# Gated-DeltaNet scan: each chunk's residual from k S and a subtraction, in place of w

**Profiler page.** The page is one execution under the profiler, slowest core; times in us unless marked ns, Lnnn a source line. Parts: engine busy times, 40 slices in busy tenths (PEclk is TensorE's granted clock), DMA queues, the critical chain, the costliest instruction groups (busy, mean ns, idle before and its releaser), DMA issues.

```text
span 2296.7 us, 29734 instructions
## 1 busy us (share of the span) xinstructions
PE 2088.2 (91%) x10079; PEld 1728.0 (75%) x10079; DVE 1370.2 (60%) x2065; ACT 978.4 (43%) x1312; POOL 150.9 (7%) x106
## 2 busy tenths in 40 slices
PE   2599999999999999999999999998299999999995
PEld 2387787888787887878787887777278888888872
DVE  6534535111637374564646454444689999999985
ACT  2311111222424425252442524322178878887862
POOL 0000000000000000000000000000012222222210
PEclk9999999999999999999999999998599999999997
DMA  5233242222202021120212155833199999999965
GB/s 195 84 100 119 73 128 65 64 75 71 63 19 73 27 61 48 32 58 22 71 28 61 38 171 186 269 117 141 60 352 373 388 383 382 378 379 392 396 272 226
DMA packets 211356, 369.55 MB, mean 161 GB/s; under 512 B 42949, under 2 KB 155382, under 8 KB 185718
## 3 DMA queue, kind: packets, MB, share of 16 engines
q1 hardware_dynamic: 193542, 321.82, 40.1%
q10 hardware_dynamic: 8416, 30.44, 3.5%
q0 software_dynamic: 9360, 16.80, 1.9%
HBM read 337.49 MB, written 48.82 MB: 168 GB/s over the span
## 4 chain that ended last, share of the span: by engine, by line
PE 80%; DVE 12%; ACT 3%; issue 3%; DMA 2%; SPq 1%; DVEq 0%; ACTq 0%; POOLq 0%
PE ps L625 35%; PE ps L2268 15%; PE ps L2306 7%; PE ps L2206 4%; PE ps L2113 2%; DVE ada_b L1285 2%; PE ps L2087 2%; PE ps L2109 2%; PE ps L2254 1%; PE ps L2030 1%; DVE h_tmp L1326 1%; PE ps L2072 1%; DMA ada_b<-in_w_ada_dram 1%; DVE qk L1455 1%; ACT w_hi L585 1%
## 5 line engine op out<-in xcount | busy, mean ns | idle before, releaser
L625 PE MATMUL ps<-h_hi,w_lo 128*128 128x512 f32 x1152 | 469.5, 408 | 2.3 <-DVE prod L1379 1.2
L530 DVE TENSOR_TENSOR mw_lo<-mw_raw,mw_hi 128x2048 fp32r<-128x2048 f32 x192 | 436.9, 2290 | 45.9 <-ACT mw_hi L525 45.9
L625 PE MATMUL ps<-h_hi,w_hi 128*128 128x512 f32 x1152 | 453.7, 394 | 0.0
L625 PE MATMUL ps<-h_lo,w_hi 128*128 128x512 f32 x1152 | 453.3, 394 | 0.0
L525 ACT ACTIVATE mw_hi<-mw_raw 128x2048 fp32r<-128x2048 f32 x192 | 368.1, 1919 | 111.6 <-PE ps L2268 65.3
L590 DVE TENSOR_TENSOR w_lo<-w_raw,w_hi 128x1024 fp32r<-128x1024 f32 x88 | 107.6, 1223 | 261.3 <-ACT w_hi L585 260.4
L625 PEld LDWEIGHTS ps<-h_hi,w_lo 128*128 128x128 f32 x1152 | 220.1, 191 | 46.6 <-issue 3.7
L625 PEld LDWEIGHTS ps<-h_hi,w_hi 128*128 128x128 f32 x1152 | 219.2, 190 | 46.9
L625 PEld LDWEIGHTS ps<-h_lo,w_hi 128*128 128x128 f32 x1152 | 219.9, 191 | 42.5 <-issue 1.9
L2268 PE MATMUL ps<-mw_hi,xT_lo 128*128 128x512 f32 x512 | 204.1, 399 | 6.8 <-DVE mw_lo L530 5.2
L2268 PE MATMUL ps<-mw_hi,xT_hi 128*128 128x512 f32 x512 | 201.1, 393 | 0.0
(11 more groups left out here) (362 smaller groups left out, 3358.1 us busy)
## 6 DMA issues: line engine op xcount, KB each, us to landing
mw_raw<-in_w_dram SPq DMA_DIRECT2D x192, 1024.0 KB, 8.4
w_raw<-in_w_in_dram SPq DMA_DIRECT2D x72, 512.0 KB, 3.9
ada_b<-in_w_ada_dram SPq DMA_DIRECT2D x9, 2048.0 KB, 7.9
y_t<-y_d SPq DMA_DIRECT2D x8, 1024.0 KB, 10.0
ada<-in_w_ada_dram SPq DMA_DIRECT2D x2, 2048.0 KB, 11.4
x_t<-in_x_dram SPq DMA_DIRECT2D x8, 512.0 KB, 3.4
w_raw<-in_w_proj_b_dram SPq DMA_DIRECT2D x8, 512.0 KB, 3.7
merged_b_d<-sc_y ACTq DMA_DIRECT2D x8, 512.0 KB, 2.6
```

The source lines that it names most:

```text
L530: dve.tensor_tensor(mw_lo[off % NSPLIT][:], mw_raw[off % NRAW][:], mw_hi[off % NSPLIT][:], ALU.subtract).then_inc(mw_lo_done, 1)
L625: last = pe.matmul(dst, lhs[:, s, k], rhs[:, k, cols], start=(k == 0 and part == 0), stop=(k == KD - 1 and part == 2))
```

**Old kernel.**

| what | value |
|---|---|
| median of three runs | 2296.72 us |
| the profiled execution's own time | 2298.5 us |
| its span | 2296.7 us |
| PE busy | 2088.2 us (91%) |
| DVE busy | 1370.2 us (60%) |
| ACT busy | 978.4 us (43%) |
| PE busy from 660.70 to 691.00 us, the first head's w products and scan | 30.30 us of 30.30 us |
| PE clock granted in the same stretch | 1.00 |
| v_new copies (L1098) waiting for PE, all heads | 43.7 us, 55 times |
| S updates (L1619) waiting for PE, all heads | 91.0 us, 48 times |

**Task.**

```python
u = jnp.einsum('bhnij,bhnjv->bhniv', t_inv, v * beta)
w = jnp.einsum('bhnij,bhnjk->bhnik', t_inv, k_beta * jnp.exp(g)[..., None])
...
def step(state, inp):
    u_n, w_n, q_n, intra_n, k_n, dec_n = inp
    v_new = u_n - jnp.einsum('bhck,bhkv->bhcv', w_n, state)
    o_n = jnp.einsum('bhck,bhkv->bhcv', q_n, state) + jnp.einsum('bhcs,bhsv->bhcv', intra_n, v_new)
    state = state * dec_n[..., None, None] + jnp.einsum('bhck,bhcv->bhkv', k_n, v_new)
    return state, o_n
```

**Change tried.** k_bg (keys scaled by beta e^g, 8 ScalarE copies a head), the products of k_bg and Y (8 a head) and the negated copies w_neg (2 a head) go. In each step after the first, TensorE multiplies the unscaled keys with S, VectorE forms resid = (k S) scale - v_beta in one instruction, and TensorE multiplies Y with resid; ScalarE's copy of v_new turns the sign. The step's order on TensorE changes, and VectorE's convolution tap stands ahead of the S update instead of behind it. k_sq is k_bg's former second use, the output of the squares.

```diff
@@ ScalarE
-                act.wait_ge(k_root, 6 * h + 6)
-                act.wait_ge(k_dec_done, TT * h + TT)
-                for t in range(TT):
-                    act.activation(k_bg[:, t], ps[:, 4 + t // 4, (t % 4) * P:(t % 4 + 1) * P], ACT.Copy,
-                                   scale=hk[:, K_BG, t:t + 1]).then_inc(k_bg_done, 1)
...
-                for n in range(2):
-                    act.wait_ge(w_mm, 2 * h + n + 1)
-                    act.activation(w_neg[:, 4 * n:4 * n + 4].rearrange("p t i -> p (t i)"), ps[:, 6 + n], ACT.Copy,
-                                   scale=-1.0).then_inc(w_neg_done, 1)
-
                 for t in range(TT):
                     act.wait_ge(vn_mm, TT * h + t + 1)
-                    act.activation(v_new[:, t % 2], ps[:, 2, 0:P], ACT.Copy).then_inc(vn_done, 1)
+                    act.activation(v_new[:, t % 2], ps[:, 6 + t % 2, 0:P], ACT.Copy, scale=(-1.0 if t else 1.0))\
+                       .then_inc(vn_done, 1)
@@ VectorE
                 for t in range(TT):
+                    if t > 0:
+                        if t >= 2:
+                            dve.wait_ge(vn_mm, TT * h + t - 1)
+                        dve.wait_ge(ks_mm, (TT - 1) * h + t)
+                        dve.scalar_tensor_tensor(out=resid[:, t % 2], in0=ps[:, 2, 0:P], scalar=hk[:, K_BG, t:t + 1],
+                                                 in1=v_beta[:, t], op0=ALU.mult, op1=ALU.subtract)\
+                           .then_inc(resid_done, 1)
+                    if t >= 4 and not last:
+                        if t == 4:
+                            dve.wait_ge(bank_free, 2 + 2 * head_tile(h, 3) + 1)
+                        conv_tap(h + 1, 1, 1, qk[:, 1], 0, k_conv, t - 4)
                     if t < TT - 1:
                         dve.wait_ge(ds_mm, (TT - 1) * h + t + 1)
...
-                    if t >= 4 and not last:
-                        if t == 4:
-                            dve.wait_ge(bank_free, 2 + 2 * head_tile(h, 3) + 1)
-                        conv_tap(h + 1, 1, 1, qk[:, 1], 0, k_conv, t - 4)
@@ TensorE
-                for a in range(2):
-                    pe.wait_ge(y_upd, 2 * NL * h + 2 * (NL - 1) + a + 1)
-                    for t in range(4 * a, 4 * a + 4):
-                        last_mm = pe.matmul(ps[:, 6 + a, (t % 4) * P:(t % 4 + 1) * P], k_bg[:, t], Y[:, t],
-                                            start=True, stop=True)
-                    last_mm.then_inc(w_mm, 1)
+                pe.wait_ge(y_upd, 2 * NL * (h + 1))
...
                 for t in range(TT):
-                    if t % 4 == 0:
-                        pe.wait_ge(w_neg_done, 2 * h + t // 4 + 1)
                     o_t = ps[:, 3 + t % 2, 0:P]
-                    last_mm = pe.matmul(ps[:, 2, 0:P], Y[:, t], v_beta[:, t], start=True, stop=(t == 0))
                     if t > 0:
                         pe.wait_ge(s_ready, (TT - 1) * h + t)
-                        last_mm = pe.matmul(ps[:, 2, 0:P], w_neg[:, t], S[:], start=False, stop=True)
-                    last_mm.then_inc(vn_mm, 1)
-                    if t >= 2:
-                        pe.wait_ge(o_copied, past(TT * h + t - 1))
-                    if t > 0:
+                        pe.matmul(ps[:, 2, 0:P], qk[:, 1, t * P:(t + 1) * P], S[:], start=True, stop=True)\
+                          .then_inc(ks_mm, 1)
+                        if t >= 2:
+                            pe.wait_ge(o_copied, past(TT * h + t - 1))
                         pe.matmul(o_t, S[:], q_dec[:, t], start=True, stop=False)
                     filler(2 * t)
+                    if t > 0:
+                        pe.wait_ge(resid_done, (TT - 1) * h + t)
+                    pe.matmul(ps[:, 6 + t % 2, 0:P], Y[:, t], resid[:, t % 2] if t else v_beta[:, 0],
+                              start=True, stop=True).then_inc(vn_mm, 1)
+                    filler(2 * t + 1)
                     pe.wait_ge(vn_done, TT * h + t + 1)
                     if t < TT - 1:
                         pe.matmul(ps[:, 5, 0:P], k_dec[:, t], v_new[:, t % 2], start=True, stop=True)\
                           .then_inc(ds_mm, 1)
                     pe.matmul(o_t, v_new[:, t % 2], intra[:, t], start=(t == 0), stop=True).then_inc(o_mm, 1)
-                    filler(2 * t + 1)
```

More of the change, by code:

```diff
@@ L195, in decoder_block @@
     intra = at("intra", [P, TT, P])
-    k_bg = at("k_bg", [P, TT, P])
+    k_sq = at("k_sq", [P, TT, P])
     k_dec = at("k_dec", [P, TT, P])
@@ L223, in decoder_block @@
     v_beta = at("v_beta", [P, TT, P])
-    w_neg = at("w_neg", [P, TT, P])
+    resid = at("resid", [P, 2, P])
+    top[0] += 4 * (TT - 2) * P
     o_raw = at("o_raw", [P, T])
@@ L414, in decoder_block @@
         vt_mm = sem("vt_mm")
-        k_bg_done = sem("k_bg_done")
         k_dec_done = sem("k_dec_done")
@@ L425, in decoder_block @@
         y_upd = sem("y_upd")
-        w_mm = sem("w_mm")
-        w_neg_done = sem("w_neg_done")
+        ks_mm = sem("ks_mm")
+        resid_done = sem("resid_done")
         s_ready = sem("s_ready")
@@ L1040, in key_norms @@
                         act.wait_ge(kt_mm, 2 * h + t // 4 + 1)
-                    ins = act.activation(k_bg[:, t], ps[:, 4 + t // 4, (t % 4) * P:(t % 4 + 1) * P], ACT.Square,
+                    ins = act.activation(k_sq[:, t], ps[:, 4 + t // 4, (t % 4) * P:(t % 4 + 1) * P], ACT.Square,
                                          accum_out=k_stat[:, 0, t:t + 1])
@@ L2104, in head_pe @@
                             pe.wait_ge(kk_done, 4 * h + 4)
-                            pe.wait_ge(k_bg_done, TT * h + TT)
+                            pe.wait_ge(k_root, 6 * h + 1)
                             pe.wait_ge(k_dec_done, TT * h + TT)
```

**Outcome.** Change in run time: +1.9%.

The changed kernel takes 2338.51 us (median of 4 runs, 2336.14 to 2339.64) against 2297.4 us before (4 runs): a ratio of 1.0186, 95% interval 1.016 to 1.0213. It is 41 us slower; the forecast was 22.5 us slower, with an upper bound of 2329.

A forecast was written before the change was run, and what follows sets the result against it. TensorE was taken to bound the scan without gaps, a wait being free only while other matmuls cover it. 7 x (2.9 + 1.5 - 1.4) + (2.9 - 1.4) = 22.5 us slower gave 2319 us, range 2307 to 2329.

The forecast's parts named there:

- Main cause: Scan, k S waiting for the new S: 0.42 us of stall, seven times a head, 2.9 us a head.
- VectorE's convolution tap ahead of the S update: Scan's fifth step: the tap waits for a ScalarE eviction, so S is updated 1.5 us later, in seven heads.
- The credit: Scan's two ends: 1.2 us saved at the start without w products and copies, perhaps 0.2 at the tail; 1.4 a head.
- The way to the other side: Wait for next head's queries, about 5 us a head, gives stalls back; kernel ends near 2286 us; faster had chance 0.06.

**Why the prediction fell short.**

**Main cause, foreseen in kind and nearly in size.** The changed kernel took 2338.5 us against 2297.4 us before, 41 us more where 22.5 were forecast. It is slower because the product of the keys with S (k S) has to wait for the new S, and the matmuls that stand between the product that makes the state change (the state product) and k S don't cover that wait. State product to k S takes 0.82 us, of which two products cover 0.45; a step takes 2.98 us instead of 2.50. With the link through S cut and every instruction kept, steps fell to 2.51 us and the kernel to 2308.9 us. In the profiles the seven stalls a head cost 3.34 us, 26.7 us in eight heads. The forecast said 0.42 us a stall, 2.9 us a head; each was 0.48. The uncovered wait alone was 0.37, a little less than forecast, but the first product after a stall also pays for its weight load (its neighbour starts 0.32 us later instead of 0.22), and that the forecast left out. This is 3.5 us of the miss.

The change puts one more trip through VectorE into the chain that the scan is serial in. By the starts in the traces, a step's chain in the changed kernel is k S to Y's product about 1.0 us (0.60 until the subtraction starts, 0.40 until TensorE follows), Y's product to the state product 0.75, state product to k S 0.82: 2.57 us. Where k S doesn't stand behind a stall, as with the second filler in its old place, the subtraction starts 0.49 us after it, and the chain is 2.46 us. Before, by the same links, it was 0.75 + 0.82 = 1.57 us. So the chain is now as long as the 2.50 us of matmuls that a step holds and leaves no slack, yet its length alone doesn't give 2.98 us: that comes from what stands where. Two fillers can cover two of the three waits. With the second filler in its old place the copy of v_new was left uncovered and a step took 3.13 us; in the new place S is, and it took 2.98. The six matmuls of the two fillers divided over all three waits were not tried, so it stays open how much of the 0.48 us the change had to cost.

**VectorE's convolution tap ahead of the S update: right.** The forecast had it delay S by 1.5 us once in each of seven heads; the fifth step took 4.42 us against 2.98, so 1.44, 10 us in all. With the tap put back behind the S update that step took 3.26 us and the kernel 2329.7 us. 0.28 us stayed, because the tap then delays the subtraction instead: both orders pay for an instruction that waits on a third engine inside a serial chain.

**The credit: the step that failed.** The prediction took 1.4 us a head for the removed w products, their copies and the scan's tail. The profiles show 0.28: 0.12 from the start of the last Y update to the first state product (2.81 before, 2.69 after; one filler more stands ahead of it now) and 0.16 from the last output product to the next work (0.91 before, 0.75 after). The rows of before, second head, where the Y update starts at 762.55:

```profile
765.36 0.39 PE L2161 MATMUL ps<-v_new,k_dec 128*128 128x128 f32 x2
...
782.86 0.38 PE L2163 MATMUL ps<-intra,v_new 128*128 128x128 f32 x2
...
783.77 1.88 PE L2030 MATMUL ps<-X,later 128*128 128x512 f32 x4
```

That is 9 us of the miss. Two things ate it. TensorE doesn't start 0.08 us after Y is ready, as the forecast had it, but 0.55: it has five more waits to step through, all met before, and they took 0.42 us once they stood behind the wait that ends last; put ahead of it, they cost nothing visible (0.55 us from Y's end to the first filler became 0.13). With eight unused products put back where the w products had stood, the first filler followed them without a gap, so behind queued matmuls the five waits cost nothing visible. The Trainium skill, "Perfetto Trace Analysis", section "Identifying Dependency Chains", says that an instruction which waits on several engines may have separate semaphore instructions placed ahead of it; the 0.42 us is what they cost here. And the scan's last output product has no filler behind it any more, so TensorE idles 0.53 us (793.47 - 792.72 less the product's 0.22) for ScalarE's copy, where the forecast had 0.2 us gained. The eight products put back, 1.8 us of matmuls, cost only 0.57 us a head in the trace and nothing measurable in the total.

**The rest, a term that the forecast put at nothing.** Of the 41.1 us between the two profiles, 26.7 are stalls on S, 10.0 the tap, and -2.4 the two ends of the scan (0.28 us in each of seven heads, 0.5 in the last). Some 7 us remain. About 3 of them are two heads in which the scan began at a lower clock. The window view (us, busy time and count of PE, PEld, DVE, ACT, POOL, then the granted clock, DMA share and GB/s) of the starts of two scans in the changed kernel; the next scan (1192 to 1196) had 1.00:

```profile
978.00:982.00 4.00, 2.97 (x14) 2.46 (x14) 0.77 (x4) 0.94 (x4) 1.90 (x1) 0.79 0.00 0
1084.00:1089.00 5.00, 4.00 (x17) 3.28 (x17) 1.00 (x4) 1.21 (x5) 1.90 (x1) 0.71 0.00 0
```

A mean of 0.79 or 0.71 is a mix of the two levels, 2.4 and 1.2 GHz; matmuls started 0.43 us apart for a while there (981.40, 981.83, 982.26) instead of 0.23. Before that TensorE had only the small products of the level loop and then idled 1.0 us for Y. In the profiled runs with that idle stretch filled by products, or cut to 0.59 us, no head began its scan so; in each of the four with it kept, some did. One profile of each is not enough to call it shown. Another 1.6 us are one more stretch at the lower clock outside the scan: in the seventh head, just behind TensorE's wait for the next head's queries, the granted clock is 0.50 from 1359.3 to 1362.5 us, and 1.00 before in the stretch that answers to it (1323.4 to 1326.6). There TensorE had idled 2.3 us; three other heads have such a stretch before and after. Some 0.8 us are the first product behind the new wait at the scan's end, 0.11 us longer in seven heads. The last 1.6 us or so are in small pieces and stay open.

**The way to the other side** was that the stalls would be given back, because TensorE waits 5 us a head for the next head's queries. They were not. That wait is the same after as before, 16.2 us in seven heads, which is 2.3 us a head and not 5, and the products behind it start later by all that the scan lost: in the second head 57.0 us after the first state product (827.42), 52.3 before (817.61).

**What to carry to other kernels.**

In a serial scan, add up the chain of one step link by link (product, copy, product, update, each with the time until the next engine starts) and compare it with the work that can fill it: trading eight off-chain products for one on-chain VectorE trip turned 1.57 us of chain under 2.50 us of work into about 2.5 us. Then look at each link by itself: what counts is the work that stands in that link, not the sum. Work removed from a busy engine is worth only what the wait behind it leaves; here 1.8 us of matmuls were worth 0.57. Put the wait that ends last behind those that are long met, and keep instructions that wait on a third engine out of the chain's engine.

**What the hardware showed that was not expected.**

- Five waits already met, behind a wait that has just ended, delay TensorE by 0.42 us (0.55 against 0.13 us from the end of the releasing instruction to the first matmul, seven heads of eight).
- After a wait for S the first 128x128 f32 product holds its neighbour back by 0.32 us instead of 0.22: 0.1 us a stall, 5 to 6 us over 56 stalls.
- TensorE's granted clock stood at a mean of 0.79 and 0.71 over 4 and 5 us at the start of two of eight scans, which took 1.4 us longer each; TensorE had idled 1.0 us just before, behind the small products of the level loop.
